# Router logits taken from unnormalised rows, turned between the output projection's tiles

**Profile.** The page is one execution under the profiler, slowest core; times in us unless marked ns, Lnnn a source line. Parts: engine busy times, 40 slices in busy tenths (PEclk is TensorE's granted clock), DMA queues, the critical chain, the costliest instruction groups (busy, mean ns, idle before and its releaser), DMA issues.

```text
span 1252.5 us, 14610 instructions
## 1 busy us (share of the span) xinstructions
PE 962.3 (77%) x6112; PEld 620.5 (50%) x6112; DVE 389.4 (31%) x700; ACT 292.1 (23%) x446; POOL 149.2 (12%) x164
## 2 busy tenths in 40 slices
PE   4799996879949986777538999999996565665641
PEld 2577774444438443434137878787775321222210
DVE  2642116762541110110278524252525200000003
ACT  4411213441111110110162434434621010100002
POOL 2300012100020202010204020202100100000000
PEclk9899997899969999999858999999998686767676
DMA  9957769970339999999671515151576499999973
GB/s 338 303 174 276 263 270 331 382 305 35 153 109 398 418 419 421 420 422 420 233 263 59 167 35 171 51 173 57 182 284 263 154 423 420 421 420 421 422 300 124
DMA packets 89596, 341.39 MB, mean 273 GB/s; under 512 B 10876, under 2 KB 35960, under 8 KB 63288
## 3 DMA queue, kind: packets, MB, share of 16 engines
q1 hardware_dynamic: 78024, 314.86, 64.3%
q0 software_dynamic: 11504, 25.56, 6.1%
HBM read 336.02 MB, written 16.94 MB: 282 GB/s over the span
## 4 chain that ended last, share of the span: by engine, by line
PE 52%; DMA 34%; DVE 9%; SPq 2%; issue 2%; ACT 1%; DVEq 0%; POOLq 0%; POOL 0%; ACTq 0%
PE bank L1180 38%; DMA ring<-in_moe_w_dram 30%; PE bank L1481 4%; PE bank L1186 3%; PE bank L1507 3%; PE bank L1209 3%; DMA ring<-in_ada_w_dram 1%; DMA arena<-y_d 1%; SPq L538 1%; SPq L592 1%; PE bank L1343 1%; DVE soft L1873 1%; DVE stat L1703 1%; DMA arena<-h_d,gidx 1%; DMA y_d<-arena,sidx 1%
## 5 line engine op out<-in xcount | busy, mean ns | idle before, releaser
L1481 PE MATMUL bank<-ring,arena 128*64 128x256 f32 (+1 forms) x2048 | 212.4, 444 | 81.0 <-DMA ring<-in_moe_w_dram 79.0
L1481 PEld LDWEIGHTS bank<-ring,arena 128*64 128x64 f32 (+1 forms) x2048 | 109.5, 136 | 183.9 <-DMA ring<-in_moe_w_dram 129.0
L1507 PE MATMUL bank<-ring,arena 128*64 128x512 f32 (+1 forms) x512 | 101.8, 716 | 57.2 <-DMA ring<-in_moe_w_dram 57.2
L1180 PE MATMUL bank<-ring_parts,hT_parts 128*128 128x512 f32 x352 | 128.5, 395 | 3.1 <-DVE arena_parts L2162 3.1
L1180 PE MATMUL bank<-hT_parts,ring_parts 128*128 128x512 f32 (+1 forms) x288 | 106.8, 371 | 0.0
L2062 DVE TENSOR_TENSOR arena<-bank,arena 128x512 f32<-128x512 f32 x12 | 8.3, 692 | 284.0 <-PE bank L1481 284.0
L1772 DVE TENSOR_TENSOR ring_parts<-ring,ring_parts 128x2048 fp32r<-128x2048 f32 x36 | 81.0, 2289 | 49.0 <-ACT ring_parts L921 49.0
L1180 PE MATMUL bank<-bc_gate_parts,ring_parts 128*128 128x512 f32 (+1 forms) x288 | 89.7, 379 | 7.4 <-DVE hT_parts L1763 4.8
L1180 PE MATMUL bank<-ring_parts,arena_parts 128*128 128x512 f32 x288 | 94.6, 392 | 0.0
L921 ACT ACTIVATE ring_parts<-ring 128x2048 fp32r<-128x2048 f32 x44 | 81.9, 1904 | 54.5 <-DMA ring<-in_w_in_e_dram 44.8
L1186 PE MATMUL bank<-con,arena 128*128 128x128 f32 x384 | 57.8, 313 | 44.8 <-DVE arena L1742 30.4
(11 more groups left out here) (205 smaller groups left out, 1065.8 us busy)
## 6 DMA issues: line engine op xcount, KB each, us to landing
ring<-in_moe_w_dram SPq DMA_DIRECT2D x192, 1024.0 KB, 26.7
ring<-in_ada_w_dram SPq DMA_DIRECT2D x48, 1024.0 KB, 14.1
ring<-in_w_in_o_dram SPq DMA_DIRECT2D x24, 1024.0 KB, 7.8
ring<-in_w_in_e_dram SPq DMA_DIRECT2D x12, 1024.0 KB, 15.2
ring<-in_w_out_o_dram SPq DMA_DIRECT2D x8, 1024.0 KB, 5.6
arena<-y_d SPq DMA_DIRECT2D x6, 1024.0 KB, 8.3
ring<-in_w_out_e_dram SPq DMA_DIRECT2D x4, 1024.0 KB, 8.5
arena<-mod_rows_d POOLq DMA_DIRECT2D x4, 1024.0 KB, 8.4
```

The costliest lines, as they stand in the source:

```text
L1180: ins = pe.matmul(where, stationary, moving, start=(start and i == 0), stop=(last and i == len(pairs) - 1))
L1481: ins = pe.matmul(bank(n)[S * i:S * (i + 1), c:c + HIDDEN], A(A_XGT + p * D + k * P + S * i, S), unit(u0 + 2 * k + w)[:, HIDDEN * e:HIDDEN ...
L1507: ins = pe.matmul(bank(n)[S * i:S * (i + 1), :], A(A_HIDT + p * 256 + k * P + S * i, S), unit(u0 + 2 * KC + per * p + i)[:, D * k + 512 * ...
```

**Starting point.**

| | before |
|---|---|
| median of 3 runs | 1256.31 us |
| profiled execution, its own time | 1254.2 us |
| span of its profile | 1252.5 us |
| TensorE matmul busy | 962.3 us (77%) |
| VectorE busy | 389.4 us (31%) |
| ScalarE busy | 292.1 us (23%) |
| GpSimd busy | 149.2 us (12%) |
| chain that ended last | PE 52%, DMA 34%, DVE 9% |

**Computes.**

```python
def rmsnorm(x, g):
    xf = x.astype(jnp.float32)
    y = xf * lax.rsqrt(jnp.mean(xf * xf, axis=-1, keepdims=True) + EPS)
    return (y * g.astype(jnp.float32)).astype(x.dtype)

def modulate(h, shift, scale):
    return h * (1 + scale) + shift
...
def hier_moe(h, gw, gb, ew, eb, w1, w3, w2):
...
    gp = jax.nn.softmax((h @ gw + gb).astype(jnp.float32), axis=-1)
...
    el = (h @ ew + eb).astype(jnp.float32).reshape(B, L, N_GROUPS, EXPERTS_PER_GROUP)
...
        x = x + g1 * y
        x = x + g2 * hier_moe(modulate(rmsnorm(x, norm2_g[layer]), sh2, sc2), *moe_w)
```

**Patch.** For each layer the router weights are multiplied by the scale vector (`scale_router`, one copy per conditioning vector, so two in layer 0). The shift vector is multiplied by the plain router weights (`shift_logits`), spread over the partitions by a product with ones (`shift_to_rows`) and added to the router bias (`add_bias`). The scale and shift vectors come turned by two more `modT` jobs per layer. TensorE turns the residual rows themselves as soon as a tile is mixed; in layer 0 tiles 0 to 2 are turned between projections, tile 3 after them, and in layer 1 both tiles after them. The logits have the turned rows as the stationary operand, so they need not be turned back. The reciprocal root multiplies the logits when VectorE reads them in `route`. `h2` is still made and stored; the last tile's `modulated` now stands inside `route`, behind the step that releases `ranks`, and in layer 1 the root is taken once for both tiles instead of tile by tile.

```diff
+    add("shift", 0)
     for i in range(8):
         add("wo", 0, i // 2, i % 2)
+        if i == 1:
+            add("bias", 0)
+        if i > 1 and i % 2 == 0:
+            add("rT", 0, i // 2 - 1, 0)
+            add("rT", 0, i // 2 - 1, 1)
+        if i == 5:
+            add("logits", 0)
...
+            def shift_logits(layer):
...
+                for s in range(2 if layer == 0 else 1):
+                    ins = product(n, bank(n)[0:1, 36 * s:36 * s + 36],
+                                  [(mod2T[:, layer, 0, k, s:s + 1], rw[:, k, :]) for k in range(KC)], mark=False)
...
+            def turn_mixed(layer, t):
+
+                pe.wait_ge(s_mixed, 4 * layer + t + 1)
+                for half in range(2):
+                    n = job("rT", layer, t, half)
+                    begin(pe, n)
+                    for k in range(4):
+                        at = (4 * half + k) * P
+                        turn(n, bank(n)[:, k * P:(k + 1) * P], res[:, t, at:at + P], P, k == 3)
...
+            def logits(layer, tiles):
...
+                for t in tiles:
+                    for half in range(2):
+                        taken(pe, job("rT", layer, t, half))
+                    product(n, bank(n)[:, 64 * t:64 * t + 36],
+                            [(hT[:, k, t * P:(t + 1) * P], scaled_router(layer, t // 2)[:, k, :]) for k in range(KC)],
+                            mark=t == TILES[layer] - 1)
...
+            shift_logits(0)
             for i in range(8):
                 project_out(i)
+                if i == 1:
+                    shift_to_rows(0)
+                if i > 1 and i % 2 == 0:
+                    turn_mixed(0, i // 2 - 1)
+                if i == 5:
+                    logits(0, range(2))
+            logits(0, [2])
+            turn_mixed(0, 3)
+            logits(0, [3])
...
+            def scale_router(layer):
+
+                dve.wait_ge(s_rw, 64 * (layer + 1))
+                for s in range(2 if layer == 0 else 1):
+                    ins = tt(scaled_router(layer, s), rw[:, :, :],
+                             mod2T[:, layer, 1, :, s:s + 1].to_broadcast([P, KC, 36]), ALU.mult)
+                ins.then_inc(s_scaled, 1)
...
-                tt(logit, bank(n)[:, 0:64 * nt].rearrange("p (t c) -> p t c", c=64)[:, :, 0:36],
-                   rb[:, :].unsqueeze(1).to_broadcast([P, nt, 36]), ALU.add).then_inc(free_s[n % BANKS], 1)
+                taken(dve, job("bias", layer))
+                for t in range(nt):
+                    ins = stt(logit[:, t, :], bank(n)[:, 64 * t:64 * t + 36], stat[:, 2, t:t + 1],
+                              router_bias(layer, t // 2), ALU.mult, ALU.add)
+                ins.then_inc(free_s[n % BANKS], 1)
...
                 tt(member, first, second, ALU.add).then_inc(s_members, 1)
+                modulated(layer, nt - 1)
...
+            rows_out(0, 3)
             reciprocal_roots(2, 4)
             modulated(0, 2)
-            modulated(0, 3)
-            keep_logits(0, 0)
-            h2_turned(0, 2)
-            h2_turned(0, 3)
-            keep_logits(0, 1)
             route(0)
...
             for i in range(4):
                 add_mixer(1, i)
-                if i == 1:
-                    reciprocal_roots(0, 1)
-                    dve.wait_ge(s_ab, 64)
-                    modulated(1, 0)
-            h2_turned(1, 0)
-            reciprocal_roots(1, 2)
-            modulated(1, 1)
-            keep_logits(1, 0)
-            h2_turned(1, 1)
-            keep_logits(1, 1)
+            add_bias(1)
+            rows_out(1, 0)
+            rows_out(1, 1)
+            reciprocal_roots(0, 2)
+            dve.wait_ge(s_ab, 64)
+            modulated(1, 0)
             route(1)
```

More of the change, by code:

```diff
@@ L113 @@
 AHEAD = 4
-AFTER_PAIR = {0: (("modT", 1, 0), ("modT", 1, 1)), 2: (("ada", 1, 2),), 5: (("ada", 1, 3),), 8: (("ada", 1, 4),),
-              11: (("ada", 1, 5),)}
+AFTER_PAIR = {0: (("modT", 1, 0), ("modT", 1, 1)), 2: (("ada", 1, 2),), 5: (("ada", 1, 3),),
+              8: (("modT", 1, 3), ("ada", 1, 4)), 11: (("modT", 1, 4), ("ada", 1, 5))}
+TURNED_AFTER = {"q": (0, 3), "k": (0, 4)}
 IN_PARTS = (("ac", 512, ()), ("ax", 1024, (2,)), ("ab", 0, (3,)), ("q", 1536, (4,)), ("k", 2048, (5,)),
             ("v", 2560, (6, 7)))
-NORM2_GROUPS = (((0, 1), (2, 3)), ((0,), (1,)))
 def plan_jobs():
@@ L148, in plan_jobs @@
             add(name, ch)
+        if name in TURNED_AFTER:
+            add("modT", *TURNED_AFTER[name])
         for a in blocks:
@@ L163, in plan_jobs @@
     add("pv", ITEMS // 4 - 1)
+    add("shift", 0)
     for i in range(8):
         add("wo", 0, i // 2, i % 2)
-    def experts(layer):
[L168 to L173, removed]
+        if i == 1:
[5 more added lines that the diff above has]
+            add("logits", 0)
+    add("rT", 0, 3, 0)
+    add("rT", 0, 3, 1)
+    def experts(layer):
         add("ranks", layer)
@@ L225, in plan_jobs @@
             add("ryT", h, t)
+    add("shift", 1)
+    add("bias", 1)
+    for t in range(2):
+        for half in range(2):
+            add("rT", 1, t, half)
+    add("logits", 1)
     experts(1)
@@ L263 @@
 A_SQUARES = 13312
-A_LOGITS = 8192
+A_ROUTER = (8192, 9728)
 A_HOT, A_VALUED = 9216, 10240
@@ L316, in backbone @@
         modT = sb("modT", [P, 2, 2, KC, 2])
+        mod2T = sb("mod2T", [P, 2, 2, KC, 2])
         stat = sb("stat", [P, 3, 4])
@@ L374, in backbone @@
         s_rw = sem("router_in")
+        s_scaled = sem("router_weights_scaled")
         s_gap, s_rexp = sem("router_gap_ready"), sem("router_exp_ready")
@@ L518, in norm_place, with scaled_router, router_bias, shift_row @@
             return A_XN1[t % 2] if layer else A_XN + (t % 2) * D
+        def scaled_router(layer, s):
+            return A(A_ROUTER[layer] + 288 * s, KC, 36)
+        def router_bias(layer, s):
+            return A(A_ROUTER[layer] + 576 + 36 * s, 36)
+        def shift_row(layer):
+            return A(A_ROUTER[layer] + 648, 72)[0:1, 0:72 if layer == 0 else 36]
         def ret_gate(h):
@@ L770, in experts @@
                 nt = TILES[layer]
-                done(pool, job("rT", layer, nt - 1, 1))
                 pool.wait_ge(s_h2_out, 64 if layer == 0 else 96)
@@ L1007, in expert_rows_turned, with squares, rows_out @@
                 base = 0 if layer == 0 else 4
-                for tiles in NORM2_GROUPS[layer]:
+                def squares(*tiles):
                     mean_squares(tiles, A(A_SQUARES, D), wait=lambda t: act.wait_ge(s_mixed, base + t + 1))
-                    roots(tiles[0], tiles[-1] + 1)
-                for t in range(nt):
+                def rows_out(t):
                     n = job("rT", layer, t, 0)
@@ L1016, in expert_rows_turned @@
                                    ).then_inc(free_s[n % BANKS], 1)
+                if layer == 0:
+                    squares(0)
+                    rows_out(0)
+                    squares(1)
+                    roots(0, 2)
+                    rows_out(1)
+                    squares(2)
+                    rows_out(2)
+                    squares(3)
+                    rows_out(3)
+                    roots(2, 4)
+                else:
+                    squares(0)
+                    rows_out(0)
+                    squares(1)
+                    rows_out(1)
+                    roots(0, 2)
                 for k in range(2):
@@ L1306, in _ @@
                             in_parts(g, k, P * ch, P), row_parts(0, k, 0, 4 * P))])
+                if name in TURNED_AFTER:
+                    mod_turn(*TURNED_AFTER[name])
                 for a in blocks:
@@ L1394, in _, with shift_to_rows @@
                 taken(pe, job("pv", g))
+            def shift_logits(layer):
+                n = job("shift", layer)
+                begin(pe, n)
+                taken(pe, job("modT", layer, 3))
+                pe.wait_ge(s_rw, 64 * (layer + 1))
+                for s in range(2 if layer == 0 else 1):
+                    ins = product(n, bank(n)[0:1, 36 * s:36 * s + 36],
+                                  [(mod2T[:, layer, 0, k, s:s + 1], rw[:, k, :]) for k in range(KC)], mark=False)
+                ins.then_inc(full_s[n % BANKS], 1)
+            def shift_to_rows(layer):
+                n = job("bias", layer)
+                begin(pe, n)
+                taken(pe, job("shift", layer))
+                product(n, bank(n)[:, 0:72 if layer == 0 else 36], [(const("ones")[0:1, :], shift_row(layer))])
+            def turn_mixed(layer, t):
+                pe.wait_ge(s_mixed, 4 * layer + t + 1)
+                for half in range(2):
+                    n = job("rT", layer, t, half)
+                    begin(pe, n)
+                    for k in range(4):
+                        at = (4 * half + k) * P
+                        turn(n, bank(n)[:, k * P:(k + 1) * P], res[:, t, at:at + P], P, k == 3)
+            def logits(layer, tiles):
+                n = job("logits", layer)
+                if tiles[0] == 0:
+                    begin(pe, n)
```

(47 more changed lines are left out.)

**Estimate beforehand.** Nothing was taken to overlap the critical chain from a layer's last projection to the gathered expert rows. Layer 1 -5.2, layer 0 +0.3 and earlier stages +0.6 sum to -4.3 us: 1252.0 us, 1248.5 to 1255.0 in 8 of 10 cases.

**Effect.** Change in run time: -0.38%.

| | before | after |
|---|---|---|
| median of 12 runs each | 1256.55 us (1253.86 to 1260.13) | 1252.13 us (1248.4 to 1254.61) |
| ratio after/before | | 0.9962, 95% interval 0.9947 to 0.9976 |
| profiled execution, its own time | 1254.2 us | 1252.91 us |
| span of its profile | 1252.5 us | 1251.2 us |
| TensorE matmul busy | 962.3 us | 968.3 us |

The change is faster by 4.4 us by the medians; the interval of the ratio allows 3.0 to 6.7 us. The two profiled executions lie only 1.3 us apart, because one execution differs from the next by several microseconds. The traces are therefore read by stretches between two events, not by clock times from the start.

What follows compares the result with a forecast made beforehand.

Steps and rivals of the forecast that it cites:

- Layer 1, reading of the logits: Layer 1 before routing: with no first wait and the logits already waiting, routing starts 8.2 us earlier.
- what the h2 inside routing takes back: Layer 1 routing: the last h2's 2.5 us cover 1.47 us of ranks, then delay VectorE; about 5.7 of 8.2 us remain.
- a late store: Layer 1: the store of the last h2 lands at about the same moment as before, perhaps a microsecond later.
- Layer 1 in all: Layer 1, last projection to gathered expert rows: a win of about 5.2 us.
- the additions done early: Layer 1: without VectorE's first wait, additions done at 955.7 us, both tiles turned and copied by 957.5.
- Layer 0: Layer 0 roughly breaks even: four logit readings cost 0.5 us, h2 inside routing hides the remaining win, indices about 0.3 us later.
- its three terms: Layer 0, TensorE before the last projection's end: shift products 1.5 us, 24 transposes 2.9 (from 1.91 for 16), 16 logit products about 3.5.
- The earlier stages: Stages before the projections: the two turned vectors of each layer cost about 0.6 us.
- The way to a slower kernel: Logit products at ranks' 0.23 us load: layer 0 loses 4 to 5 us, layer 1 keeps 2; about 1259 us.

**Why the prediction was right, and where a step was off.**

The prediction said 1252.0 us, a gain of 4.3 us. Measured were 1252.13 us and a ratio of 0.9962 (0.9947 to 0.9976); on another occasion the same kernel had 0.9955 (0.9939 to 0.9970), 5.7 us. The direction and the layer were reasoned rightly, as the terms below show. That the median lies 0.13 us from the forecast is luck: the interval alone is 3.7 us wide, and layer 1's term was too small.

**The cause of the gain.** In layer 1 the time from the end of the last output product to the first expert product fell from 36.14 us to 29.14 us in one trace and 30.31 us in another. It fell because the logits are formed from the residual rows and VectorE makes the additions first, so the logits no longer wait for the normed rows. With layer 1 alone changed the stretch was 30.23 us and the ratio 0.9979 (0.9965 to 0.9993). Layer 0's time from TensorE's first work in the projection stage to its first expert product was 96.90 us before and 96.89 us in one trace of the change; in the other it was 98.62 us, with a fall of TensorE's clock. With layer 0 alone changed the ratio was 1.0007 (0.9992 to 1.0022). The gain is layer 1's, as forecast. Behind that stretch nothing was lost: layer 1's first expert product to the end took 262.16 us before, 262.45 and 262.31 us after.

**Layer 1, reading of the logits: forecast 8.2 us earlier.** It came 8.36 us earlier, 7.20 instead of 15.56 us after the last output product.

**Layer 1, what the h2 inside routing takes back: forecast 2.5 us.** Reading to indices grew from 9.29 to 11.42 us, so 2.13 us. The prediction saw that `ranks`, TensorE's product inside routing, is too short to cover the two passes of VectorE that make an h2, but then charged them in full. VectorE had stood idle for 0.52 us at that place, which the h2 now fills, and the reading of the logits grew by 0.18 us: 2.5 less 0.52 plus 0.18 is about what was measured. With that h2 put back in front of routing the indices came 0.48 us later, so where it stands is worth only that much in layer 1.

**Layer 1, a late store: forecast up to 1 us lost.** This didn't happen; the prediction charged half a microsecond for it. The first gather is still released by the indices and is issued 1.02 us after the indices (978.23 to 979.25), as before (979.05 to 980.09, 1.04 us).

**Layer 1 in all: forecast 5.2 us.** This term was mis-sized: 7.0 and 5.8 us in the two traces of the change, 5.9 us with layer 1 alone changed. What was off is the charge of 0.5 us for the late store and some 0.4 us too much for the h2. From the indices to the first expert product the traces have 11.29 us before and 10.52 and 11.68 us after, a spread of 1.2 us in unchanged work that no forecast of a single value can hold.

**Where that win was said to come from.** The prediction listed the additions done early as a first step and let the rest follow at known durations. It didn't see how closely the parts hang together. With the folded weights in both layers but VectorE's old order in layer 1, layer 1's stretch was 35.22 us and the ratio 0.9992 (0.9977 to 1.0007); with the new order in layer 1 but logits from h2 it was 39.91 us and the ratio 1.0028 (1.0014 to 1.0042). Each half alone gives 0.9 us or costs 3.8 us of stretch; both give 5.8 to 7.0 us. One reason is plain order: early additions only help if the turn can follow them at once, and raw rows let it; with logits from h2 TensorE stood idle for 6.88 us before its first turn. The other is TensorE's clock. With the old order TensorE was idle for 2.77 us between turning the two tiles, the granted clock was 0.54 behind that, and the logit products took 6.62 us; with the new order the gap is 0.22 us, the clock 1.00 and the products take 3.66 us, hidden behind VectorE's h2. This agrees with the Trainium skill, "TensorE: Matmul & The Clock Gate", Part 1, which says that a clock gate halves the array's rate depending on how busy TensorE has been recently. That the idle time brought the fall is read from these traces; no run changed the idle time alone. Of the 4.57 us by which the old order's reading is later, an estimate from these rows gives 2.96 us to the slower products and 1.61 us to the order.

**Layer 0: forecast 0.3 us slower.** It was 0.0 us in the trace without the clock fall, made of large parts that cancel. The last projection was forecast to end about 8 us later (its three terms add to 7.9); counted from the first work it ended 7.93 us later (63.10 against 55.17 us). The reading then comes 7.14 instead of 17.22 us after it, 2.15 us won in all where 1.6 were forecast; the four readings and the h2 inside routing take back 1.61 us, and the gather 0.53 us.

**The earlier stages: forecast 0.6 us.** The chain of waits of the changed kernel shows the two added turns in layer 0's input projections at 0.22 us each:

```profile
139.75 0.22 PE bank L1230 x2
...
165.56 0.22 PE bank L1230 x2
```

The rest can't be resolved, so this term of the sum is not shown. A kernel with not one instruction changed ahead of the projections began them at 282.60 us where the kernel before began at 278.49 us.

**The way to a slower kernel: logit products at 0.23 us a load.** At full clock they took 0.11 us a record (3.66 us for 32). In layer 0 the slow rate came for the last tile only, 16 records in 3.26 us, and hidden: they ended at 353.51, before VectorE's reading at 353.90. Something else cost time there: in one of the five traces that have layer 0's change the clock fell to 0.57 right behind the logit products of tiles 0 and 1, and part of the following products ran slowly; the stretch was 98.62 us then, 1.7 us more. In layer 1 it is what the old order of VectorE would have brought.

**What stays open.** With layer 1 alone changed, layer 1's stretch was 30.23 us and layer 0's 97.03 us, yet the whole fell only to 0.9979 (0.9965 to 0.9993) of before, less than the full change in both of its comparisons (0.9962 and 0.9955). The intervals overlap, so this may be noise; the traces show no place where layer 0's part should help. How much of the loss under VectorE's old order is the clock is an estimate from rows. No run kept TensorE busy in that gap.

**What to carry to other kernels.**

When a norm's scale, a row factor and a shift are linear in front of a small product, fold them into the weights and the bias, and let the product work on raw rows: what the chain waits for is then the addition, not the normed row. Do it together with the order that lets the raw rows arrive early; test the two halves apart, as either alone may be worth nothing or be a loss. Work moved off the chain is only gone if something long enough covers it. What covers it is the idle time that the engine had there, 0.52 us in layer 1, and not the length of the other engine's product, 1.47 us: of the 2.45 us moved into layer 1's routing 1.97 us came back.

**What the runs showed of the hardware that was not expected.**

Short products ran at about half rate after a short pause. In layer 1, 32 records with 36 moving columns took 3.66 us where TensorE had been idle for 0.22 us before the turn ahead of them, and 6.62 us where it had been idle for 2.77 us, at a granted clock of 1.00 and 0.54. In layer 0 of the changed kernel 16 such records took 1.87 us right behind full-width products, and 16 more took 3.26 us a moment later, behind 0.88 us idle; the granted clock from 351 to 354 us was 0.50.

The clock can also fall with no idle time at all. In one trace TensorE ran the 32 short records back to back in the middle of full-width projections (3.76 us from 326.72), and part of the products behind them ran at a lower clock (granted 0.57 from 330 to 334 us). In the timeline of that trace eight records take 5.29 us:

```profile
326.72 3.76 PE L1224 MATMUL bank<-arena,hT 128*128 128x36 f32 x32
...
330.29 5.29 PE L1224 MATMUL bank<-ring,arena 128*128 128x512 f32 x8
```

and in the second trace of the same kernel they take 3.68 us behind the same short records:

```profile
324.55 3.66 PE L1224 MATMUL bank<-arena,hT 128*128 128x36 f32 x32
328.04 3.68 PE L1224 MATMUL bank<-ring,arena 128*128 128x512 f32 x8
```

The same program on the same data had both, so a cost of 1.7 us in one trace need not belong to the change. Three more kernels with the same layer 0 schedule up to this point did not show the fall there. What brings it no run isolates.
